# Squared ReLU of two quadrants placed behind the fourth PSUM copy of an item instead of the second

## The chip, the cores and the metric

One Trainium2 chip, one of its cores. The time is device time in microseconds (us) of one launch; the kernel before takes 3260.42 us, the median of three runs (3258.44 to 3265.19).

## The reference, cut to what matters

The program runs two transformer blocks over 1024 tokens of width 1024 in float32. The change sits in the last part of the second block, its MLP, in the first of the two products there:

```python
def squared_relu_mlp(x, w1, w2):
    hdn = jnp.square(jax.nn.relu(jnp.einsum('bld,df->blf', x, w1.astype(jnp.float32))))
    return jnp.einsum('blf,fd->bld', hdn, w2.astype(jnp.float32))
```

`x` is the layer-normed h, 1024 x 1024. The hidden width is 4096, so `w1` is 1024 x 4096.

## The kernel before, in words

Everything is kept transposed (features on the 128 partitions, tokens along the row). The hidden rows are computed in `QUADS` = 8 groups q = 0 to 7 of 512 hidden features. In each group the product with w1 is done by a fast matrix scheme of seven block products m1 = 1 to 7 instead of eight, in the order 1, 2, 6, 7, 5, 4, 3. One such block product of one group is an **item** n; there are 56 items, 0 to 55, listed as `items`. The seven items of q = 0 are plain (two passes of four 512-column matmuls). The other 49 are split once more by the same scheme, into seven **passes** m = 1 to 7 of two matmuls of 256 columns each; a float32 matmul stands in the trace as two records, so one pass is four records on line 3261.

TensorE (PE) takes the passes in the order of `PASSES`: 1(n), 7(n-1), 5(n), 2(n), 4(n-1), 6(n), 3(n), then 1(n+1), 7(n) and so on (m(n) is pass m of item n). Pass 6 adds to the PSUM bank that pass 1 wrote, pass 3 to that of pass 5, pass 7 to that of pass 6, and pass 4 to the same one again. Each therefore waits until the bank's interim value was read.

ScalarE (ACT) does these reads, on line 3298 (`Quads.copy`): t1 after pass 1, t5 after pass 5, t2 after pass 6, and c21, the finished fourth block, after pass 4. Pass 6(n) waits for t1(n), 3(n) for t5(n), 7(n) for **t2(n)**. The buffers of t1 and t5 lie in `conformer`; the one of t2 in `consts_sb` for even n and in `small_sb` for odd n.

VectorE (DVE) forms the blocks c11, c12 and c22 of an item on line 3306 (c12(n) needs t2(n) and pass 3(n), c22(n) needs pass 7(n), and pass 4(n) waits for c22(n)), and between them the sums over items on line 4425 (`combine`): U2 and C11 after item m1 = 6, U3 after 7, U4 and C22 after 5, C21 after 4, C12 after 3, then four operands T3, T1, T2, T4 of the next product. C11, C22, C21, C12 are the four quadrants of the group's hidden rows.

ScalarE also applies the activation to each quadrant, in place: a Relu (line 4253) and a Square (line 4255) over 128 x 1024 values. The keys are R11, R22, R21, R12 with the group q. `activated_after(n - 2)` gives the one that belongs to item n: R11(q) at item (q, 5), R22(q) at item (q, 3), R21(q) and R12(q) at the first two items of group q + 1. The order of ScalarE's queue is written by hand in the loop of lines 4260 to 4285, and once more in `copies_in_order`, as waits are counts of one semaphore in that order. For an item n of two levels it is t1(n), t5(n), Relu and Square, c21(n-1), t2(n); c21(n-1), which belongs to the item before, stands third, and t2(n) fourth.

GpSimd (POOL) forms the sums of weight blocks ahead of TensorE in `level_sums`: S1 (line 3324), S2 (3328), S3 (3331), S4 (3336) for a group, and s1, s3, s2, s4 of an item (lines 3344, 3345, 3347, 3349), which passes 5, 7, 6 and 3 of it wait for. They go round three buffers, so those of item n wait for pass 7 of item n-3; S2 of group q waits for the last pass of item (q-1, 3). For group 1 it also forms block sums of x (`more`, lines 3359 to 3364).

SyncE (SP) stores the activated quadrants and the operands to DRAM in `store_operand` (line 4103), waiting for the Square, in the order B11 (R11), B22 (R22), B21 (R21); in group 7 the first loads of the second product, `late.load_hidden` (3429) and `late.load_weights` (3448), stand between these stores. The second product (`LastProduct`, matmuls on line 3476) begins behind pass 4(55). DVE's `late.right_sums(0)` (lines 3534 to 3539), which reads the first loaded hidden block, stands between c11(55) and c12(55).

Of the kernel before, what the change touches and what calls it, by code (L numbers as in the profile page):

```python
# [3589 lines left out]
def attention_and_mlp(env, ring, mixers, last_units, sum_of_y, first, sums_before, first_sems):  # L3590
# [62 lines left out]
    LAST_N = len(items)  # L3653
# [14 lines left out]
    with stage(env, "mem_in", "r_added",  # L3668
# [65 lines left out]
        def combined_after(n):  # L3734

            if not 4 <= n < LAST_N:
                return []
            q, m1 = items[n]
            if m1 < 3:
                return [(name, q - 1) for name in (operands[0:2] if m1 == 1 else operands[2:4])]  # L3740
            return [(name, q) for name in combined[m1] + (operands if (q, m1) == (0, 3) else ())]

        def activated_after(n):

            return [("R" + name[1:], q) for name, q in combined_after(n) if name[0] == "C"]

        first_part = lambda n: 0 if n == 9 else 1
        late_combined = {1: (), 5: (), 6: ("U2",), 7: ("U3", "U4", "C22", "R22"), 4: ("C21", "R21", "R11"), 2: (), 3: ()}

# [80 lines left out]
        two_level = lambda n: 0 <= n < LAST_N and n not in quads.plain  # L3830
# [34 lines left out]
        def copies_in_order():  # L3865

            order = []
            for n in range(LAST_N + 1):
                if n in quads.plain:
                    order += [("p0", n), ("p1", n)]  # L3870
                else:
                    activated = [(kind, name, q) for name, q in activated_after(n - 2) for kind in ("relu", "square")]
                    order += activated * (n == 10) + [("t1", n), ("t5", n)] * two_level(n) + activated * (n != 10)
                order += [("c21", n - 1)] * two_level(n - 1)
                if n in quads.plain:
                    order += [(kind, name, q) for name, q in activated_after(n - 2) for kind in ("relu", "square")]
                order += [("t2", n)] * two_level(n)
            order += [(kind, name, q) for name, q in activated_after(LAST_N - 1) for kind in ("relu", "square")]
            return order + [("late", "first", m1) for m1 in LAST_ORDER]

        order = []
# [8 lines left out]
        order = []  # L3890
# [274 lines left out]
        @block.scalar  # L4165
        def _(act):
            def evict(dst, product, i, n=BANK):
                product.wait_done(act, i)
                product.take(nc.scalar.activation(dst, product.out(i, n), ACT.Copy), i)

            def squares(n, rows=range(8)):
                for i in rows:
                    j = 8 * n + i
                    act.wait_ge(centred, j + 1)
                    if n not in last_sq or i < 5:
                        if j >= 2:
                            act.wait_ge(sq_added, sums_until(n, i - 2))
                    nc.scalar.activation(sq_of(n, i), x_of(i, n), ACT.Square).then_inc(sq_ready, 1)

            def std(n):  # L4180
                if n in (1, 2):
                    act.wait_ge(var_done, n)
                elif n == 0:
                    early.wait(act, "var", n)
                else:
                    made.wait(act, "var", n)
                if n:
                    act.wait_ge(scaled, 8 * n)
                if n in last_sq:
                    nc.scalar.activation(rcol, var(n)[:, 0:CHUNKS], ACT.Sqrt, scale=1.0 / D, bias=env.col("eps5")).then_inc(std_ready, 1)  # L4190
                    return
                nc.scalar.activation(rstd, var(n), ACT.Sqrt, scale=1.0 / D, bias=env.col("eps5")).then_inc(std_ready, 1)

            def shifts(n, steps=range(8)):
                for at in steps:
                    i = order_in(n)[at]
                    act.wait_ge(scaled, 8 * n + at + 1)
                    xn = x_of(i, n)
                    nc.scalar.activation(xn, xn, ACT.Identity, bias=env.col(f"{names[n]}_b_2", i)).then_inc(h_ready, 1)  # L4199

            def norm(n, i):
                if i == 1:
                    squares(n)
                if i == 3:
                    std(n)
                    shifts(n)

            def expo(c):
                act.wait_ge(max_step, 2 * c + 2)
                if c >= 2:  # L4210
                    act.wait_ge(turned, c - 1)
                for h in range(HEADS):
                    ins = nc.scalar.activation(by_h(sc[c % 2])[:, h, :], by_h(scores)[:, h, :], ACT.Exp, scale=XA_SCALE,
                                               bias=mx[c % 2][:, h:h + 1], accum_out=sums[c % 2][:, h:h + 1])
                ins.then_inc(exp_ready, 1)

            def take_probs(c):
                act.wait_ge(turned, c + 1)
                t = (c % 4) * P
                nc.scalar.activation(p3[:, :, t:t + P], turned_ps.rearrange("p (j t) -> p j t", j=8), ACT.Copy  # L4220
                                     ).then_inc(probs_taken, 1)

            def weighed(h):
                for i in range(8):
                    act.wait_ge(pv_done, 8 * h + i + 1)
                    plan.take(nc.scalar.activation(half_of(env, of, i, h), plan.out(pv[h] + i), ACT.Copy), pv[h] + i)

            norm(0, 1)
            norm(0, 3)
            for i in range(8):  # L4230
                evict(half_of(env, qf, i, 0), query[0], i)
                norm(1, i)
            for i in range(8):
                evict(half_of(env, qf, i, 1), query[1], i)
                if i % 2 == 0:
                    if i:
                        take_probs(i // 2 - 1)
                    expo(i // 2)
            take_probs(3)
            weighed(0)  # L4240
            for c in range(4):
                if c:
                    take_probs(3 + c)
                expo(4 + c)
            take_probs(7)
            weighed(1)
            norm(2, 1)
            norm(2, 3)
            def squared_relu(n):
                for name, q in activated_after(n):  # L4250
                    to = {"R11": a_[q % 2], "R22": e_, "R21": d_, "R12": c_[q % 2]}[name]
                    blocks.wait(act, "C" + name[1:], q)
                    copied.mark(nc.scalar.activation(to, to, ACT.Relu), "relu", name, q)
                    copied.wait(act, "relu", name, q)
                    copied.mark(nc.scalar.activation(to, to, ACT.Square), "square", name, q)

            for n in range(LAST_N + 1):
                if n in quads.plain:
                    quads.plain_copy(act, n, "p0")
                    if n == 0:  # L4260
                        squares(3, range(4))
                    quads.plain_copy(act, n, "p1")
                    if n == 0:
                        squares(3, range(4, 8))
                    elif n == 1:
                        std(3)
                    if two_level(n - 1):
                        quads.copy(act, n - 1, "c21")
                    squared_relu(n - 2)
                    continue  # L4270
                if n == 10:
                    squared_relu(n - 2)
                if n < LAST_N:
                    quads.copy(act, n, "t1")
                    quads.copy(act, n, "t5")
                if n == 3:
                    shifts(3, range(4, 8))
                if n != 10:
                    squared_relu(n - 2)
                if two_level(n - 1):  # L4280
                    quads.copy(act, n - 1, "c21")
                if n < LAST_N:
                    quads.copy(act, n, "t2")
                if n == 2:
                    shifts(3, range(4))
            squared_relu(LAST_N - 1)
            for m1 in LAST_ORDER:
                if m1 == LAST_ORDER[-1]:
                    squares(4)
                    std(4)  # L4290
                    shifts(4)
                late.copy_first(act, m1)
            squares(5)
            std(5)
            shifts(5)
# [509 lines left out]
```

## Time and profile before

| | |
|---|---|
| median of three runs | 3260.42 us |
| profiled execution, own time | 3265.7 us |
| its span in the trace | 3263.9 us |
| mean granted TensorE clock | 0.987 |
| PE, DVE, ACT, POOL busy, share of the span | 97%, 53%, 24%, 32% |
| first product of the MLP | 2516.3 to 2887 us, its items of two levels behind group 0 from 2581 us |
| second product and end | 2887 to 3263.9 us |

A row of the timeline gives start, duration, engine, line, operation, tiles written and read, shapes, the count of instructions merged into the row, and in brackets the idle time of the engine before it and what is thought to have ended it. Matmul records overlap: their starts are one pace apart, their ends later. A row of the windows view gives the stretch, its length, the busy time of PE, of PE's weight loads (PEld), of DVE, ACT and POOL with the count of records, then the granted clock, the DMA share and GB/s. The releaser in brackets is inferred: the event that came last before the start among those that the profile connects with it.

### The profile page before, as it was taken

Reading aid. Unit: us, or ns where it says so; the run is one execution under the profiler, and the core shown is the slowest. Engines: PE = TensorE matmul, PEld = TensorE weight load, DVE = VectorE, ACT = ScalarE, POOL = GpSimd, SP = SyncE. Lnnn points to the kernel's source line nnn. Section 1 sums busy time; section 2 is a strip of 40 time slices with the busy share of each in tenths; the row PEclk is TensorE's granted clock in tenths of the full one; section 3 lists DMA queues with packets and bytes.
Section 4 is the critical chain, followed back from the end, with each engine's and each line's share of the span. In section 5 each row is a group of like instructions: output and inputs, shape, how many; then the busy total and the mean of one; then the engine's idle time right before and its main releaser. Section 6 shows DMA issues by size and latency. Waiting matters only on the chain.

```text
span 3263.9 us, 31100 instructions
## 1 busy us (share of the span) xinstructions
PE 3166.2 (97%) x11832; PEld 1832.6 (56%) x11832; DVE 1734.9 (53%) x2550; ACT 772.5 (24%) x1297; POOL 1036.0 (32%) x818
## 2 busy tenths in 40 slices
PE   8989998999999999999999999999999999999997
PEld 3446464864444444444444454544554588888886
DVE  2386976742543444444333755653124655567876
ACT  3333334321110100101222333403212344410002
POOL 0010040003342333432211000153014698865555
PEclk9999999999999999999999999999999999999998
DMA  4211101241011111112212212202112233367652
GB/s 138 65 51 40 51 19 63 66 155 64 27 44 46 52 39 39 48 42 71 71 60 71 65 52 65 65 26 90 65 49 80 103 136 136 114 222 257 220 192 91
DMA packets 185860, 273.71 MB, mean 84 GB/s; under 512 B 7665, under 2 KB 134129, under 8 KB 185201
## 3 DMA queue, kind: packets, MB, share of 16 engines
q1 hardware_dynamic: 185712, 271.72, 24.5%
q8 instruction: 96, 1.57, 0.2%
q14 instruction: 52, 0.42, 0.0%
HBM read 231.85 MB, written 39.85 MB: 83 GB/s over the span
## 4 chain that ended last, share of the span: by engine, by line
PE 83%; DVE 8%; POOL 5%; ACT 2%; issue 1%; DMA 0%; SPq 0%; DVEq 0%; POOLq 0%; ACTq 0%
PE psum L1795 22%; PE psum L181 10%; PE psum L3476 9%; PE psum L2320 8%; PE psum L402 7%; PE psum L3261 5%; PE psum L1836 3%; PE psum L4029 3%; PE psum L1824 2%; DVE arena L1337 2%; DVE arena L1335 2%; PE psum L3278 1%; PE psum L555 1%; PE psum L4006 1%; PE psum L3967 1%
## 5 line engine op out<-in xcount | busy, mean ns | idle before, releaser
L1795 PE MATMUL psum<-arena 128*128 128x512 f32 x1736 | 746.4, 592 | 1.9 <-DVE arena L2099 1.9
L1795 PEld LDWEIGHTS psum<-arena 128*128 128x128 f32 x1736 | 329.4, 190 | 417.2 <-issue 412.1
L2022 DVE TENSOR_TENSOR arena<-arena,psum 128x512 f32<-128x512 f32 x336 | 221.3, 684 | 458.7 <-PE psum L1795 275.5
L3476 PE MATMUL psum<-arena 128*128 128x256 f32 x1568 | 342.6, 382 | 0.2 <-POOL arena L3497 0.2
L402 PE MATMUL psum<-arena 128*128 128x512 f32 x768 | 337.0, 598 | 4.9 <-DVE arena L1193 4.9
L181 PE MATMUL psum<-arena 128*128 128x512 f32 x768 | 332.4, 592 | 1.5 <-ACT arena L4199 1.5
L285 POOL TENSOR_TENSOR arena<-arena 128x512 f32<-128x512 f32 (+1 forms) x190 | 220.9, 1196 | 349.8 <-DMA arena<-w_ffn_gate 164.9
L3476 PEld LDWEIGHTS psum<-arena 128*128 128x128 f32 x1568 | 299.8, 191 | 42.4 <-POOL arena L3497 0.8
L3261 PE MATMUL psum<-arena 128*128 128x256 f32 x1080 | 247.9, 383 | 13.5 <-DVE arena L3306 4.4
L402 PEld LDWEIGHTS psum<-arena 128*128 128x128 f32 x768 | 146.4, 192 | 188.7 <-issue 187.0
L2320 PE MATMUL psum<-arena 128*128 128x512 f32 x576 | 251.1, 594 | 0.0
L181 PEld LDWEIGHTS psum<-arena 128*128 128x128 f32 x768 | 145.8, 190 | 182.1 <-issue 180.6
L3261 PEld LDWEIGHTS psum<-arena 128*128 128x128 f32 x1080 | 205.2, 191 | 47.7 <-DVE arena L3306 5.5
L2320 PEld LDWEIGHTS psum<-arena 128*128 128x128 f32 x576 | 108.9, 190 | 136.1 <-issue 136.1
L4425 DVE TENSOR_TENSOR arena<-arena 128x1024 f32<-128x1024 f32 x88 | 146.4, 1664 | 13.0 <-ACT arena L3289 8.4
L1943 ACT ACTIVATE arena<-psum 128x512 f32<-128x512 f32 x22 | 13.1, 597 | 536.6 <-PE psum L1795 536.6
L4545 POOL TENSOR_TENSOR arena<-arena 128x512 f32<-128x512 f32 x75 | 98.6, 1315 | 102.3 <-DVE arena L4302 71.1
L3141 POOL TENSOR_TENSOR arena<-small_sb,consts_sb 128x512 f32<-128x512 f32 x16 | 16.2, 1042 | 324.3 <-PE psum L2398 169.6
L2140 POOL TENSOR_TENSOR arena<-arena 128x512 f32<-128x512 f32 x42 | 53.2, 1266 | 194.7 <-ACT arena L1925 194.5
L1836 PE MATMUL psum<-arena 128*128 128x512 f32 x256 | 112.5, 592 | 0.0
L4029 PE MATMUL psum<-arena 128*128 128x512 f32 x224 | 97.0, 593 | 0.9 <-DVEq L241 0.9
L3494 POOL TENSOR_TENSOR arena<-arena 128x512 f32<-128x512 f32 x28 | 45.4, 1622 | 139.7 <-PE psum L3476 41.5
(536 smaller groups left out, 4175.5 us busy)
## 6 DMA issues: line engine op xcount, KB each, us to landing
arena<-w_in SPq DMA_DIRECT2D x42, 1024.0 KB, 5.3
arena<-mlp_w SPq DMA_DIRECT2D x72, 512.0 KB, 6.9
arena<-mlp_w SPq DMA_DIRECT2D x8, 2048.0 KB, 8.5
mlp_hidden_T<-arena SPq DMA_DIRECT2D x32, 512.0 KB, 2.6
arena<-mlp_hidden_T SPq DMA_DIRECT2D x16, 1024.0 KB, 5.4
arena<-w_out SPq DMA_DIRECT2D x12, 1024.0 KB, 5.2
mlp_hidden_B<-arena SPq DMA_DIRECT2D x24, 512.0 KB, 2.6
arena<-mlp_hidden_B SPq DMA_DIRECT2D x12, 1024.0 KB, 5.5
```

The source lines that it names most:

```text
L181: mm = nc.tensor.matmul(self.out(i, x.shape[1]), part, x, start=(kk == 0), stop=(kk == self.kt - 1))
L285: return g.tensor_tensor(to[:, 0:kn, :], block_of(*a), block_of(*b), op)
L402: mm = nc.tensor.matmul(ps, slot(u)[:, k, m * P:(m + 1) * P], hn(k, h), start=(k == 0), stop=(k == KD - 1))
L1795: mm = nc.tensor.matmul(ps, left, right, start=(k == 0), stop=(k == kn - 1))
L1836: mm = nc.tensor.matmul(ps, raw(v)[:, k, m * P:(m + 1) * P], half_of(env, N0, k, h), start=(k == 0), stop=(k == KD - 1))
L2022: return v_.tensor_tensor(dst, dst, tiles.ps(*key), op)
L2320: mm = nc.tensor.matmul(ps, slot(n)[:, k, m * P:(m + 1) * P], x_half(k, h), start=(k == 0), stop=(k == KD - 1))
L3261: mm = self.env.nc.tensor.matmul(self.ps(n, m), left[:, k, :], right[:, k, :], start=(m in (1, 5, 2) and k == 0), stop=(k == 1), skip_grou ...
L3476: mm = self.env.nc.tensor.matmul(ps[:, 256 * r:256 * r + 256], left[:, s, r * P:(r + 1) * P], right[:, s, :], start=(first and s == 0 and ...
L4029: mm = nc.tensor.matmul(ps, left, mix_right[m](k), start=(k == 0), stop=(k == 3))
L4425: blocks.mark(v_.tensor_tensor(to, one, two, op), name, q)
L4545: fin(pool, nc.gpsimd.tensor_tensor(dst, dst, src, ALU.add), sem, value)
```

## The change

Two of the four activations of a group, R11 and R22, are taken from behind t5(n) and put behind t2(n), for every item of two levels but item 10. That is R11(q) at item (q, 5) and R22(q) at item (q, 3) for q = 1 to 7: items 11, 13, 18, 20, 25, 27, 32, 34, 39, 41, 46, 48, 53 and 55, fourteen pairs of Relu and Square. R21 and R12, group 0 and all the instructions themselves stay.

```diff
+        def activated_late(n):
+
+            return [key for key in activated_after(n - 2) if key[0] in ("R11", "R22") and n != 10 and two_level(n)]
+
...
                 else:
-                    activated = [(kind, name, q) for name, q in activated_after(n - 2) for kind in ("relu", "square")]
+                    activated = [(kind, name, q) for name, q in activated_after(n - 2) if (name, q) not in activated_late(n)
+                                 for kind in ("relu", "square")]
                     order += activated * (n == 10) + [("t1", n), ("t5", n)] * two_level(n) + activated * (n != 10)
                 order += [("c21", n - 1)] * two_level(n - 1)
...
                 order += [("t2", n)] * two_level(n)
+                order += [(kind, name, q) for name, q in activated_late(n) for kind in ("relu", "square")]
...
-            def squared_relu(n):
-                for name, q in activated_after(n):
+            def squared_relu(keys):
+                for name, q in keys:
...
                 if n != 10:
-                    squared_relu(n - 2)
+                    squared_relu([key for key in activated_after(n - 2) if key not in activated_late(n)])
                 if two_level(n - 1):
                     quads.copy(act, n - 1, "c21")
                 if n < LAST_N:
                     quads.copy(act, n, "t2")
+                squared_relu(activated_late(n))
```

## Rows read from the trace of the kernel before

**Rows 1.** Windows view of the stretch of two-level items: busy time by engine, clock
```profile
2604.00:2886.00 282.00, 271.74 (x1233) 235.07 (x1233) 164.47 (x208) 115.65 (x230) 240.71 (x206) 0.99 0.35 132
```
**Rows 2.** Waits of PE, 2500 to 2900 us: us in total, times, longest
```profile
PE psum L3261 <- ACT small_sb L3298: 4.0, 2, 3.0
PE psum L3261 <- POOL consts_sb L3349: 3.0, 2, 1.5
PE psum L3261 <- POOL arena L3349: 3.0, 2, 1.5
```
**Rows 3.** Timeline of PE: the pace, a stall at item 25, the two at item 55
```profile
2651.64 12.25 PE L3261 MATMUL psum<-arena 128*128 128x256 f32 x56
2663.72 1.03 PE L3261 MATMUL psum<-small_sb,consts_sb 128*128 128x256 f32 x4
...
2688.61 5.34 PE L3261 MATMUL psum<-arena 128*128 128x256 f32 x24
2695.45 7.14 PE L3261 MATMUL psum<-arena 128*128 128x256 f32 x32 [1.49 <-POOL consts_sb L3349]
...
2883.40 1.10 PE L3261 MATMUL psum<-arena 128*128 128x256 f32 x4 [1.03 <-ACT small_sb L3298]
2886.00 1.13 PE L3261 MATMUL psum<-arena 128*128 128x256 f32 x4 [1.50 <-DVE arena L3306]
```
**Rows 4.** Timeline of ACT at item 25: Relu, Square, t2(25)
```profile
2692.61 1.06 ACT L4253 ACTIVATE arena<-arena 128x1024 f32<-128x1024 f32 x1 [2.55 <-DVE arena L4425]
2693.70 1.06 ACT L4255 ACTIVATE arena<-arena 128x1024 f32<-128x1024 f32 x1
...
2694.93 0.38 ACT L3298 ACTIVATE small_sb<-psum 128x256 f32<-128x256 f32 x1
```
**Rows 5.** Timeline of POOL near item 25: s3(25), S4(3), s4(27)
```profile
2681.28 0.73 POOL L3345 TENSOR_TENSOR arena<-arena 128x256 f32<-128x256 f32 x1
...
2688.16 3.33 POOL L3336 TENSOR_TENSOR arena<-arena 128x1024 f32<-128x1024 f32 x1
...
2694.64 0.72 POOL L3349 TENSOR_TENSOR consts_sb<-arena,consts_sb 128x256 f32<-128x256 f32 x1
```
**Rows 6.** Timeline of DVE near item 25: C11(3), U3(3), c22(25)
```profile
2689.54 3.04 DVE L4425 TENSOR_TENSOR arena<-arena 128x1024 f32<-128x1024 f32 x1
...
2695.68 1.22 DVE L4425 TENSOR_TENSOR arena<-arena 128x1024 f32<-128x1024 f32 x1
2696.81 0.42 DVE L3306 TENSOR_TENSOR arena<-psum,conformer 128x256 f32<-128x256 f32 x1
```
**Rows 7.** Timeline of all engines at item 11
```profile
2598.64 3.69 PE L3261 MATMUL psum<-arena 128*128 128x256 f32 x16 [1.87 <-DVE arena L3306]
...
2604.77 0.38 ACT L3298 ACTIVATE small_sb<-psum 128x256 f32<-128x256 f32 x1
2604.85 0.73 POOL L3344 TENSOR_TENSOR consts_sb<-arena 128x256 f32<-128x256 f32 x1
...
2605.29 2.05 PE L3261 MATMUL psum<-arena 128*128 128x256 f32 x4 [2.96 <-ACT small_sb L3298]
...
2608.76 2.35 POOL L3336 TENSOR_TENSOR arena<-arena 128x1024 f32<-128x1024 f32 x1
```
**Rows 8.** Windows view behind the stall of item 11: the granted clock
```profile
2604.55:2611.37 6.82, 6.08 (x14) 4.88 (x15) 2.41 (x4) 1.25 (x5) 6.66 (x7) 0.50 0.19 77
```
**Rows 9.** Timeline of DVE at item 55: first late right sum, c22(55)
```profile
2880.78 1.43 DVE L3534 TENSOR_TENSOR arena<-arena 128x512 f32<-128x512 f32 x1
...
2885.53 0.42 DVE L3306 TENSOR_TENSOR arena<-psum,conformer 128x256 f32<-128x256 f32 x1
```
**Rows 10.** Timeline of SP: the first two hidden loads, behind the store of B11(7)
```profile
2870.26 1.27 SPq L3429 DMA_DIRECT2D arena<-mlp_hidden_B  x2
```
**Rows 11.** DMA view: issues by tile, KB each, us from issue to landing
```profile
arena<-mlp_hidden_B SPq DMA_DIRECT2D x12, 1024.0 KB, 5.5
```
**Rows 12.** The page, costliest groups: the matmuls of the second product
```profile
L3476 PE MATMUL psum<-arena 128*128 128x256 f32 x1568 | 342.6, 382 | 0.2 <-POOL arena L3497 0.2
```

More of the change, by code:

```diff
@@ L4268, in _ @@
                         quads.copy(act, n - 1, "c21")
-                    squared_relu(n - 2)
+                    squared_relu(activated_after(n - 2))
                     continue
                 if n == 10:
-                    squared_relu(n - 2)
+                    squared_relu(activated_after(n - 2))
                 if n < LAST_N:
@@ L4278, in _ @@
                 if n != 10:
-                    squared_relu(n - 2)
+                    squared_relu([key for key in activated_after(n - 2) if key not in activated_late(n)])
                 if two_level(n - 1):
@@ L4283, in _ @@
                     quads.copy(act, n, "t2")
+                squared_relu(activated_late(n))
                 if n == 2:
                     shifts(3, range(4))
-            squared_relu(LAST_N - 1)
+            squared_relu(activated_after(LAST_N - 1))
             for m1 in LAST_ORDER:
```

## Prediction, made before the changed kernel was run

> **What bounds the kernel now.** I first read the windows view of the stretch that the change touches. PE is busy 271.74 of 282.00 us, POOL 240.71, DVE 164.47, ACT only 115.65 [rows 1]. So the stretch is TensorE's, and a change of ScalarE's order can give back no more than PE's stalls there. Second, PE's waits: 4.0 us in two waits are put down to an ACT copy into `small_sb` (t2 of an odd item), 6.0 us in four to POOL's line 3349 [rows 2]. Third, the timeline, to find which pass waited. Counting passes and copies off in the order of the code, the first two are pass 7(11) and pass 7(55), and the four marked POOL are pass 7 of items 25, 32, 39 and 46, the (q, 5) items of q = 3 to 6. A pass 7(n) waits for s3(n) of POOL and for t2(n) of ACT.
>
> For item 25 the rows decide which. s3(25) was made at 2681.28 + 0.73 = 2682.01 us, 13.4 us early; the sum that ended last, at 2694.64 + 0.72 = 2695.36, is s4(27), which item 25 does not read [rows 5]. t2(25) ended at 2694.93 + 0.38 = 2695.31, and PE started at 2695.45, 0.14 later [rows 3, 4]. At item 11, where the view itself names ACT, the same two ends are 2605.15 and 2605.29, also 0.14 apart [rows 7]. So I read all four POOL labels as t2 arriving late: Relu and Square of R11 started at 2692.61, when C11(3) was there, and c21 and t2 stood behind them [rows 4]. C11(3) was late because DVE took 3.04 us for it, beside POOL's S4(3) at 3.33 us [rows 5, 6]; the same forms take 1.22 and 2.35 us elsewhere [rows 6, 7].
>
> **The four stalls of items 25, 32, 39, 46.** The pace is (2663.72 - 2651.64) / 56 = 0.2157 us a record, 0.863 us a pass [rows 3]. The six passes (24 records) from 2688.61 are issued by 2693.79; pass 7(25) came at 2695.45, 1.66 us late (the idle of 1.49 leaves out the overhang of a record's end, 0.17) [rows 3]. With the change t2(25) needs only pass 6(25), three paces before 2693.79, at 2691.2 with its end about 1.0 later, so 2692.2; plus 0.38 us of copy it is there near 2692.6, 1.2 us before PE wants it. c21(24) in front of it is ready earlier still. Removed: 1.66 us, four times: 6.6 us.
>
> What is late next? Pass 4(25) would be wanted three paces later, at 2696.38, and waits for c22(25). DVE can start c12(25) when pass 3(25) ends, near 2693.1, then does U3(3) and c22(25), 0.42 us each for the first and last. U3 costs between 1.22 and 3.04 us [rows 6], which puts the end of c22 between 2695.2 and 2697.0: no stall, or one of 0.6 us. U3 moves from a time when POOL had just ended s4(27) into that group's 256-column sums (0.72 to 0.73 us each [rows 5]), not beside a long one like S4, so I take no stall and keep 4 x 0.6 = 2.5 us for the range. The Trainium skill (SBUF, State Buffer, section "Who interferes with whom") says that a DVE instruction with two SBUF inputs and a GpSimd one reading SBUF lock each other out for a whole instruction; the rows of C11 and S4 agree (3.04 and 3.33 against 1.22 and 2.35), and by it U3 waits at most one such short sum, which also leaves no stall and the sum as it is.
>
> **The same pair where it stands now.** Relu and Square take 1.06 us each, 2.2 together [rows 4]. Behind t2(n) they hold up t1(n+1), t5(n+1). t2(n) ends 0.4 us after pass 6(n); t1(n+1) is ready two paces, 1.7 us, after it, so t1 is held by about 2.6 - 1.7 = 0.9 us. Pass 6(n+1), which waits for it, comes four paces (3.45 us) after pass 1(n+1); less 0.17 and 0.38 that is a slack of 2.9. t5(n+1) is ready two paces later than t1 and is not held. So: hidden. At the eight other items (13, 18, 20, 27, 34, 41, 48, 53) PE had no such wait, so nothing is removed and, by this slack, nothing added.
>
> **Item 11.** Pass 7(11) was wanted at 2598.64 + 16 x 0.2157 = 2602.09 and came at 2605.29 [rows 7], 3.2 us late. The change removes this wait, but the next one stands right behind it: pass 5(12) needs s1(12), which POOL ended at 2604.85 + 0.73 = 2605.58 [rows 7]. Before, pass 5(12) followed one slow pass (2 x 0.863) behind 2605.29, at 2607.0. The gain there is 1.3 us; if DVE's U3(1), now some 2.4 us earlier, collides with POOL's work ahead of s1(12), as C11 with S4 at about 1 us, it is 0.3. The second matter is the clock: behind this stall it stood at 0.50 for 6.82 us, that is 1.2 GHz instead of 2.4 [rows 8], worth 3.4 us at most. With the change PE's idle is 2.6 to 3.6 us (from 2603.1, the end of pass 7(11), to 2605.7 or 2606.7) instead of 3.0, so I expect the clock to fall again. If it doesn't, S4(1), ended at 2608.76 + 2.35 = 2611.11 [rows 7], holds pass 1(13); before, that pass came near 2613.5 (2.5 slow passes to 2611.37, 2.5 at full pace), so the gain is at most 2.4. Item 11: 0 to 2.4, I take 0.4, as the likelier fall of the clock leaves the state of before.
>
> **Item 55, and what follows.** Pass 7(55) loses its 1.03 us, but pass 4(55) at 2886.00 waits for c22(55), which DVE ended at 2885.53 + 0.42 = 2885.95 behind the late right sums from 2880.78 [rows 3, 9]. DVE did not wait for t2(55) (ended 0.14 before 2883.40). So 0 here; two idles become one of 2.7 us. If the clock falls after it, as behind item 11, up to 3.4 us are lost at the start of the second product [rows 8].
>
> SP's queue: the Square of R11(7) can end up to 2.2 us later, since C11(7) was early, and with it the store of B11(7) and the hidden loads issued at 2870.26 [rows 10]. At 5.5 us to land [rows 11] the first is there at 2878.0 instead of 2875.8; with store and two loads sharing the queue at twice that, 2883.5. DVE wants it at 2880.78 [rows 9]. I take the first; the second costs 2.7 us. The store of B22(7) goes back 1.3 us; the weights behind it belong to the second late item, one item of 56 records (12 us) away. The second product lets PE wait only 0.2 us in all [rows 12], so what is won before it stays won to the end.
>
> **Sum.** 6.6 + 0.4 + 0 = 7.0 us. The profiled execution would take 3265.7 - 7.0 = 3258.7; it lies 5.3 us over the median of 3260.42, by no part of this stretch that I can name, so I take the difference from the median: 3253.4 us. A measurement of this kernel can tell about 0.2%, 6.5 us, from no change, and the sum is hardly more.
>
> **Rivals.** (a) The clock falls behind the joined idle of item 55: gain 3.6, 3256.8 us. For it: the fall at item 11 [rows 8]; against: idle here is a little shorter. 0.15. (b) The clock stays up at item 11, or the group runs smoother than I count: gain 9, 3251.4 us. 0.17. (c) The labels are right and POOL holds the four passes: only item 11's 0.4 is left, 3260.0 us. For it: the label, and POOL's 240.71 us [rows 1]; against: the 13.4 us by which s3(25) was early. 0.06. The Trainium skill (Perfetto Trace Analysis, section "Identifying the Most-Contended Engine") would have the engine with the highest occupancy improved first, which here is not ACT at 41%; taken alone it gives (c)'s time. (d) Slower: quadrants C11 or C22 end so late on DVE that Relu and Square, now in front of t1(n+1) and t5(n+1), hold passes 6 and 3 of the next item. It decides once Relu starts later than 0.9 us behind the end of pass 6(n) by more than the 2.0 us left of t1's slack. If DVE's pace makes that 1 us at each of the 14 items, 14 us come and 7.0 go: 3267.4 us. Against: C11(3), the latest kind, was ready at 2692.6, when t2(25) would be. 0.04.
>
> **How the numbers follow.** The forecast case has 0.58, with gains of 4.5 (6.6 less 2.5, plus 0.4) to 8.5; about two thirds of it lies above 6.5. Faster: 0.38 + 0.17 = 0.55. Slower: 0.03 of (d). The rest, 0.42, is within 0.2%. The range, 3248.5 to 3258.5, takes in (a), (b), the forecast's own bounds and some us by which medians of three runs scatter (3258.44 to 3265.19), and leaves out (c) and (d).
>
> **What would show it.** After: the four waits marked POOL line 3349 are gone and POOL's times in those items are the same; t2 of the (q, 5) items ends within 0.5 us of pass 6; pass 5(12) waits for s1(12); at item 55 one DVE wait of 2.7 us; t1 of the next items is up to 0.9 us later, with no wait of PE for `conformer`. The four waits still there would prove (c), waits of PE for t1 or t5 (d), a clock of 0.50 behind 2880 us (a). The forecast is wrong if c22 of the (q, 5) items holds pass 4, or the first hidden load comes after 2880.8.

## The result, and the profile of the changed kernel

| | before | after |
|---|---|---|
| median of 22 executions each, us | 3263.31 (3257.12 to 3267.75) | 3259.06 (3253.96 to 3263.37) |
| profiled execution, us (its span) | 3265.7 (3263.9) | 3258.99 (3257.2) |
| mean granted TensorE clock in it | 0.987 | 0.988 |

The ratio is 0.9987, with a 95% interval of 0.9981 to 0.9993: the kernel is 4.2 us faster, 0.13%, where 7.0 us were forecast. That is inside the 0.2% which the prediction called no change, and the time, 3259.06 us, lies 0.6 us above its range. The kernel before, in 22 executions, has 3263.31 us and not the 3260.42 of three. So of the 5.7 us between forecast and result 2.9 us come from the base and 2.8 us from the gain. The two profiled executions are single ones; four of each kernel are compared further down, and they differ among themselves.

The page of the changed kernel, first its busy times, then two of the costliest groups of instructions:

```profile
span 3257.2 us, 31100 instructions
PE 3163.5 (97%) x11832; PEld 1832.1 (56%) x11832; DVE 1733.1 (53%) x2550; ACT 772.6 (24%) x1297; POOL 1040.0 (32%) x818
...
L3261 PE MATMUL psum<-arena 128*128 128x256 f32 x1080 | 244.7, 380 | 6.4 <-DVE arena L3306 5.7
...
L3476 PE MATMUL psum<-arena 128*128 128x256 f32 x1568 | 344.4, 383 | 0.8 <-POOL arena L3497 0.8
```

PE's waits in the changed kernel, 2500 to 2900 us (total, times, longest), against [rows 2]:

```profile
PE psum L3261 <- DVE arena L3306: 5.7, 4, 2.8
PE psum L3261 <- POOL consts_sb L3344: 3.3, 1, 3.3
PE psum L3261 <- POOL arena L3364: 0.7, 1, 0.7
PE psum L3261 <- POOL arena L3347: 0.5, 1, 0.5
```

The four waits marked line 3349 are gone, and so are both on `small_sb`. What stands instead is a wait on line 3344 at item 11 and a longer one on DVE at item 55. The windows view of the changed kernel gives the touched stretch, the idle time ahead of pass 4(55) and what follows it (length, busy us of PE, weight load, DVE, ACT, POOL, then granted clock, DMA share, GB/s):

```profile
2604.00:2877.00 273.00, 267.10 (x1229) 232.88 (x1230) 161.29 (x207) 115.77 (x228) 245.09 (x206) 1.00 0.36 135
2874.01:2876.77 2.76, 0.00 (x2) 0.00 (x1) 2.67 (x5) 1.08 (x2) 0.00 (x0) 1.00 0.47 166
2877.71:2881.12 3.41, 3.41 (x9) 2.71 (x9) 2.16 (x3) 2.02 (x3) 0.00 (x0) 0.50 0.97 321
```

The stretch that took 282 us [rows 1] takes 273, at a clock of 1.00 throughout. But behind pass 4(55) the clock stood at 0.50, that is 1.2 GHz, for 3.41 us. Last, PE's timeline in the changed kernel at items 11, 24 to 25, and 55, for [rows 3, 7]:

```profile
2598.74 4.56 PE L3261 MATMUL psum<-arena 128*128 128x256 f32 x20 [1.87 <-DVE arena L3306]
2606.59 1.13 PE L3261 MATMUL psum<-arena,consts_sb 128*128 128x256 f32 x4 [3.29 <-POOL consts_sb L3344]
...
2686.31 12.25 PE L3261 MATMUL psum<-arena 128*128 128x256 f32 x56
2698.40 1.03 PE L3261 MATMUL psum<-arena,consts_sb 128*128 128x256 f32 x4
...
2868.67 5.34 PE L3261 MATMUL psum<-arena 128*128 128x256 f32 x24
2876.77 1.19 PE L3261 MATMUL psum<-arena 128*128 128x256 f32 x4 [2.76 <-DVE arena L3306]
2877.75 2.77 PE L3476 MATMUL psum<-arena 128*128 128x256 f32 x6
```

PE goes through items 24 and 25 in 56 records without a gap, where it had stopped for 1.49 us before. Seen by PE's starts, the changed kernel is ahead by 0.5 us at pass 5(12) (2606.59 against 2607.13) and by 2.5 us at pass 1(13) (2611.08 against 2613.55). Item 18 then gives back 0.7 (an idle of 0.5 us for DVE), item 20 gains 0.6, and each of items 25, 32, 39 and 46 adds 1.7. The lead is 9.23 us at pass 4(55) (2886.00 against 2876.77), 7.5 behind the slow clock and 6.7 at the end, after a POOL wait of 0.8 us in the second product.

### The profile page after: what moved, and what is told of

Same layout as the page of the kernel before. It is cut to its first block, busy times and chain, and to the rows that moved or that the text cites. A ratio compares the mean times of both kernels' runs of the same rounds, so it can differ in the third digit from the quotient of the medians.

```text
span 3257.2 us, 31100 instructions
## 1 busy us (share of the span) xinstructions
PE 3163.5 (97%) x11832; PEld 1832.1 (56%) x11832; DVE 1733.1 (53%) x2550; ACT 772.6 (24%) x1297; POOL 1040.0 (32%) x818
## 4 chain that ended last, share of the span: by engine, by line
PE 87%; DVE 8%; POOL 2%; ACT 2%; issue 1%; DMA 0%; SPq 0%; DVEq 0%; POOLq 0%; ACTq 0%
PE psum L1795 22%; PE psum L181 10%; PE psum L3476 9%; PE psum L3261 8%; PE psum L2320 8%; PE psum L402 7%; PE psum L1836 3%; PE psum L4035 3%; PE psum L1824 2%; DVE arena L1337 2%; DVE arena L1335 2%; PE psum L555 1%; PE psum L3278 1%; PE psum L4012 1%; PE psum L3973 1%
```

## The experiments

### The change once more

The changed kernel again, to see which parts of the above come back. The experiments ran on three chips, and each ratio is against the kernel before on the same chip.

> The changed kernel once more, beside its parts. Theory A (the four waits of pass 7 at items 25, 32, 39, 46 are all that is gained, 1.7 us each, and the clock of TensorE decides the rest): 6.8 us gained at the four in any trace; behind the joined idle of 2.8 us at item 55 the granted clock falls to 0.50 in most executions, for 3.4 or 6.8 us, at 1.7 to 3.4 us of loss; the median is 4 to 5 us under that of the kernel before. Theory B (the joined idle costs nothing, and the median's smaller gain comes from many small waits that the traces of two executions don't show): no fall of the clock behind item 55 in this trace, and waits of PE in the stretch that add up to 2 us or more beyond those of items 11 and 55.

Measured: 3258.31 us, median of 12 executions, ratio 0.9986 (0.9978 to 0.9995) against 3262.38 of 35. The four waits are gone again, item 11 waits 3.29 us for line 3344 with the clock up. The joined idle of item 55 is there, but no fall of the clock followed. This is a window of the repeated kernel, columns as above:

```profile
2873.92:2880.00 6.08, 6.08 (x28) 5.38 (x29) 3.85 (x5) 4.15 (x5) 1.34 (x1) 1.00 0.97 330
```

So the loss behind item 55 comes in some executions only. The expectation that the clock falls there in most executions missed in this trace; the median is 4.1 us lower, within the 4 to 5 us expected.

### R11 alone, R22 alone, and four of R11's places

The change moves R11 in seven items and R22 in seven. Three kernels take it apart, each by one line of the changed kernel:

```diff
         def activated_late(n):
-            return [key for key in activated_after(n - 2) if key[0] in ("R11", "R22") and n != 10 and two_level(n)]
# R11 alone
+            return [key for key in activated_after(n - 2) if key[0] == "R11" and n != 10 and two_level(n)]
# R22 alone
+            return [key for key in activated_after(n - 2) if key[0] == "R22" and n != 10 and two_level(n)]
# R11 at the four items whose waits were marked POOL
+            return [key for key in activated_after(n - 2) if key[0] == "R11" and n in (25, 32, 39, 46)]
```

> Only R11 is moved (items 11, 18, 25, 32, 39, 46, 53); R22 stays where it was. Theory A: the four waits are gone, and item 55 has its two idles (1.0 and 1.5 us) with a pass between them as in the kernel before, so the clock stays up there: 1.5 to 3 us faster than the changed kernel, 6 to 8 us faster than before. Theory B: the same as the changed kernel within 0.5 us.

> Only R22 is moved (items 13, 20, 27, 34, 41, 48, 55). Theory A: the four waits of 1.5 us stand as before, item 11 as before, item 55 has one idle of 2.8 us with a fall of the clock in most executions: 0 to 3 us slower than the kernel before. Theory B: within 0.5 us of the kernel before. If R22's seven places had a gain of their own it would be 1 us or more faster than before.

> Only R11 of groups 3 to 6 is moved (items 25, 32, 39, 46). Theory A: exactly these four waits go, 1.66 us each, 6.6 us in the trace; items 11 and 55 are as before, with whatever the clock does there: 6 to 7 us faster than before, the same as with R11 moved everywhere within 1 us. If item 11 had a part in the gain, this one is slower than R11 alone by 0.5 to 2 us. If the rival of the prediction holds (POOL made the four waits), nothing is gained.

| | median us | ratio to before | stretch, us |
|---|---|---|---|
| R11 alone | 3257.86 | 0.9981 (0.9972 to 0.9989) | 281.06 |
| R22 alone | 3261.82 | 0.9998 (0.9989 to 1.0006) | 286.72 |
| four of R11 | 3258.64 | 0.9986 (0.9977 to 0.9994) | 281.25 |
| whole change, again | 3258.31 | 0.9986 (0.9978 to 0.9995) | 280.98 |

"Stretch" is, here and below, from PE's start of pass 2(11) to its start of pass 4(55). In the first two profiled executions it is 290.25 us before (2595.74 to 2886.00) and 280.93 after (2595.84 to 2876.77). PE's waits with R22 alone, 2500 to 2900 us:

```profile
PE psum L3261 <- DVE arena L3306: 5.4, 4, 2.8
PE psum L3261 <- POOL arena L3349: 3.0, 2, 1.5
PE psum L3261 <- ACT small_sb L3298: 3.0, 1, 3.0
PE psum L3261 <- POOL consts_sb L3349: 1.5, 1, 1.5
```

and with R11 moved at the four items alone:

```profile
PE psum L3261 <- ACT small_sb L3298: 4.0, 2, 3.0
PE psum L3261 <- DVE arena L3306: 3.9, 3, 1.9
```

The second fence settles the label. Relu and Square of ScalarE moved behind t2 in four items, nothing of POOL's order changed, and all four waits put down to POOL went (the kernel before never shows fewer than two of them in the traces below). Item 11 and item 55 waited as before (3.0 and 1.0 us on `small_sb`). Those four places have the same ratio as the whole change, and R22's seven places show no gain. They only turn the 1.0 us of ACT at item 55 into a longer wait on DVE. R11 alone keeps item 55 as it was and has the lowest ratio of the four, though the intervals overlap.

Several of the expectations missed in size. R11 alone was to be 6 to 8 us faster than before and 1.5 to 3 us faster than the whole change; by the medians it is 4.5 and 0.45 us. That is Theory B of its expectation, the same as the changed kernel within 0.5 us, so this pair doesn't show that the joined idle of item 55 costs anything. The four places alone were to give 6 to 7 us and gave 3.7. With R22 alone the joined idle of 2.75 us stood at item 55, and the clock stayed up behind it.

The first fence held a surprise: three waits of line 3349, not four. R22 alone leaves R11 at its old place, so by the prediction item 25's wait had no reason to be missing.

### The kernel before, three times more

No edit; one execution each.

> The kernel before, unchanged, for one more trace of it. Its trace that the prediction read is of one execution 3.3 us over the median of 35. Theory A (that trace is typical but for the clock at item 11): from pass 2(11) to pass 4(55) about 288.6 us if the clock falls for 3.4 us at item 11 (290.25 where it fell for 6.8), with all four waits of 1.5 us in front of pass 7 of items 25, 32, 39 and 46. Theory C (the four waits hang on how far DVE and POOL have drifted against PE when group 3 begins, and other executions miss some of them; the run with R22 alone moved missed that of item 25): one to four of them missing, 1.7 us less for each, 283 to 287 us. Then the change has less to take away than that trace shows.

> The same once more, since the question is how much one execution differs from the next. Theory A: 288.6 or 290.3 us from pass 2(11) to pass 4(55), four waits. Theory C: fewer waits, 283 to 287 us.

> The kernel before for a fourth trace. Two of three had four waits of pass 7 and 290.3 us, one had three and 286.4. Theory: the first wait (item 25) is there only where the clock fell for 6.8 us at item 11, since only then C11(3) starts behind S4(3) on the shared way into SBUF and takes 3.04 us instead of 1.22. So 290.3 us with a fall of 6.8 us, or 286.4 us with one of 3.4 us; any other pairing speaks against it.

PE's waits in the first of them, in which item 25's wait is missing:

```profile
PE psum L3261 <- ACT small_sb L3298: 4.0, 2, 3.0
...
PE psum L3261 <- POOL arena L3349: 3.0, 2, 1.5
PE psum L3261 <- POOL consts_sb L3349: 1.5, 1, 1.5
```

and in the third, in which those of items 25 and 39 are:

```profile
PE psum L3261 <- POOL arena L3349: 1.5, 1, 1.5
PE psum L3261 <- POOL consts_sb L3349: 1.5, 1, 1.5
```

The second has all four. Four traces of the kernel before thus show 4, 3, 4 and 2 of these waits. The timeline of the third execution of before tells them apart: first on DVE U2(5) and C11(5) at item 39, where there was no wait, and U2(6) and C11(6) at item 46, where there was; then S4(5) and S4(6) on POOL.

```profile
2769.09 1.22 DVE L4425 TENSOR_TENSOR arena<-arena 128x1024 f32<-128x1024 f32 x1
...
2770.82 1.22 DVE L4425 TENSOR_TENSOR arena<-arena 128x1024 f32<-128x1024 f32 x1
...
2811.76 1.67 DVE L4425 TENSOR_TENSOR arena<-arena 128x1024 f32<-128x1024 f32 x1
...
2813.68 3.04 DVE L4425 TENSOR_TENSOR arena<-arena 128x1024 f32<-128x1024 f32 x1
...
2770.85 3.41 POOL L3336 TENSOR_TENSOR arena<-arena 128x1024 f32<-128x1024 f32 x1
2812.30 3.33 POOL L3336 TENSOR_TENSOR arena<-arena 128x1024 f32<-128x1024 f32 x1
```

Where U2 is over before S4 starts and C11 starts 0.03 us before S4, C11 takes 1.22 us and S4 pays (3.41). Where U2 is still running when S4 starts, S4 takes 3.33 us, C11 starts 1.38 us after S4 and takes 3.04 us, Relu and Square come late, and PE waits 1.5 us for t2. Every group q = 3 to 6 of the four traces has one form or the other, the long C11 in each case with the wait (13 times) and the short one without it (3 times). The Trainium skill (SBUF, State Buffer, section "Who interferes with whom") has the engine that issued first keep the other out by an exclusive lock. The trace agrees: the long C11(6) ends 1.09 us after S4(6), nearly its whole 1.22 us, and S4's extra 1.0 us in this form fits a wait for U2, which ran for 1.13 us more after S4's start. The prediction set S4's 3.33 us against C11; by the lock C11, which started later, can't be its cause. The two forms differ by more than a hundredth of a microsecond: U2 starts 1.76 us before S4 in the one and 0.54 us before it in the other.

The clock behind item 11 differs too. It stood at 0.50 for 6.8 us in two of the four traces of before and for 3.4 us in the other two. Both facts show in the stretch: 286.43, 290.30 and 284.64 us, beside 290.25 of [rows 1]'s execution. The expectation of the third tied item 25's wait to the length of the slow clock at item 11. For that item it holds: C11(3) takes 3.04 us in the two traces with 6.8 us of slow clock and 1.22 us in the two with 3.4 us. In the changed kernel, four traces of it, C11(3) takes 3.04 us in the one with 6.8 us and 1.22 us in the three others. R22 alone fits too: 3.4 us, and 1.22 us for C11(3), so no wait at item 25. The count of waits thus depends on the clock. That a PE which is 1.7 us later brings DVE and POOL together in the other order is the likely reason, argued and not shown. For the number it missed: expected were 286.4 us, and it took 284.64 with one wait fewer than in the first repetition, that of item 39, which the clock at item 11 doesn't explain. Behind item 55 the clock fell in one of the four, the first repetition:

```profile
2879.56:2882.96 3.40, 2.84 (x7) 2.30 (x8) 0.72 (x3) 2.50 (x3) 0.00 (x0) 0.50 0.96 311
```

### The changed kernel, twice more

> The changed kernel for a third trace of it; of two so far the clock fell behind item 55 in one. Theory (the clock's falls differ between executions and cost the changed kernel part of what it won): from pass 2(11) to pass 4(55) 280.9 to 281.0 us if the clock stays up at item 11; if it falls there, up to 2 us more. The idle in front of pass 4(55) is 2.75 us in any case, and behind it the second product starts at 0.50 for 3.4 us, 1.7 us lost, in about half of the executions.

> The same for a fourth trace: 281 us in the stretch, idle of 2.75 us at item 55, a fall of the clock behind it in about half of the executions. Rival (the fall in one trace was chance that the joined idle has no part in): no fall here nor in the third.

The stretch took 280.95 and 282.88 us. The expectation was a fall behind item 55 in about half of the executions; it came in both. In the second the clock fell at both places. Windows of that execution:

```profile
2603.09:2609.90 6.81, 5.58 (x13) 4.51 (x14) 0.42 (x1) 0.44 (x2) 6.65 (x8) 0.50 0.20 79
2876.15:2879.56 3.41, 3.10 (x7) 2.53 (x8) 0.73 (x2) 2.45 (x3) 0.00 (x0) 0.50 0.95 270
```

Taken together, four traces of each kernel:

| | before | after |
|---|---|---|
| waits for t2 at items 25, 32, 39, 46 | 4, 3, 4, 2 | none |
| slow clock at item 11, us | 6.8, 3.4, 6.8, 3.4 | 0, 0, 0, 6.8 |
| stretch, us | 290.25, 286.43, 290.30, 284.64: mean 287.9 | 280.93, 280.98, 280.95, 282.88: mean 281.4 |
| traces with a slow clock behind item 55 | 1 | 3 |
| from pass 4(55) to the last matmul, mean us | 367.6 | 369.0 |

The stretch gains 6.5 us in the mean, and 1.4 us of it are given back behind pass 4(55). That leaves 5.1 us by traces, where the medians say 4.2. That the joined idle makes the fall more likely is suggested and not shown: with the traces of the parts, the clock fell behind the joined idle in three of five (not with R22 alone), and behind the two split idles in one of seven.

### The late right sums moved behind c22(55)

If the joined idle at item 55 is what now lets the clock fall, DVE's late right sums are to blame: they stand between c11(55) and c12(55), ahead of c22(55), which pass 4(55) waits for [rows 9]. The changed kernel with the sums directly behind c22(55) on DVE (and the same in the list of orders):

```diff
+                if n == LAST_N:
+                    late.right_sums(dve, 0)
...
-                    elif n == LAST_N - 1:
-                        late.right_sums(dve, 0)
```

> The changed kernel with DVE's late right sums of the second product's first item taken from between c11(55) and c12(55) and put behind c22(55). Theory: DVE's 3.3 us of these sums are what holds pass 4(55), so the joined idle of 2.8 us at item 55 shrinks to under 0.5 us and the clock can't fall behind it; pass 6 of the first late item comes 3.5 us after its start, by when the sums are made, or waits up to 1 us. 2 to 3 us faster than the changed kernel in the trace, 2 to 4 in the median. Rival (the late product waits for the sums as long as pass 4(55) did): a wait of 2 us or more on line 3476, and no gain.

Measured: 3257.44 us, median of 7 executions (3251.64 to 3257.99), ratio 0.9974 (0.9963 to 0.9986). PE's timeline at item 55 of this kernel:

```profile
2869.11 5.34 PE L3261 MATMUL psum<-arena 128*128 128x256 f32 x24
2875.64 1.13 PE L3261 MATMUL psum<-arena 128*128 128x256 f32 x4 [1.19 <-DVE arena L3306]
2876.61 3.62 PE L3476 MATMUL psum<-arena 128*128 128x256 f32 x16
```

The idle is 1.19 us instead of 2.76, and in this trace the clock didn't fall behind it (it did at item 11, for 3.4 us). The second product doesn't wait for the sums: PE has no wait on line 3476, so the rival is refuted. I had expected less than 0.5 us of idle: I overlooked that C21(7), 1.22 us on DVE, still stands ahead of c22(55). That is a miss in size; the direction holds. It is the lowest ratio of all kernels tried. Its interval overlaps that of the changed kernel, which wasn't measured beside it, and one trace can't show that the clock stays up more often, so it is perhaps better and not shown to be.

### The same, with POOL's sums of x behind item 12's weight sums

At item 11 the next one late is s1(12) on POOL, behind the sums for B22. Those were moved one item back, on top of the last kernel:

```diff
-        more_after = {10: "T4", 11: "B22"}
+        more_after = {10: "T4", 12: "B22"}
```

> As the one before it, and POOL's block sums of x for B22 put behind the weight sums of item 12 instead of before them, so that s1(12) is made some 7 us earlier. If POOL's s1(12) is all that holds pass 5(12) in the changed kernel (3.3 us idle), this idle goes or shrinks to under 1 us, pass 1(13) is held by S4(1), which ends when it did, and 1 us is gained at pass 1(13) at most; the clock has less reason to fall. 0 to 2 us faster than the one before it.

Measured: 3255.07 us, median of 12 (3254.29 to 3264.05), ratio 0.9978 (0.9969 to 0.9987): by the ratio no better than the last one, where 0 to 2 us were expected. PE and POOL of this kernel at items 12 and 13, and a window behind it:

```profile
2615.96 1.65 PE L3261 MATMUL psum<-arena 128*128 128x256 f32 x3 [4.71 <-POOL arena L3336]
...
2611.36 1.27 POOL L3364 TENSOR_TENSOR arena<-arena 128x512 f32<-128x512 f32 x1
2612.59 3.32 POOL L3336 TENSOR_TENSOR arena<-arena 128x1024 f32<-128x1024 f32 x1
...
2616.00:2619.40 3.40, 3.40 (x8) 2.77 (x9) 0.00 (x0) 0.38 (x1) 3.32 (x5) 0.50 0.00 0
```

The wait for s1(12) went, and one of 4.71 us for S4(1) came, since S4(1) now runs beside DVE (3.32 us instead of 2.35) and ends at 2615.91. So in this trace the new order moved the wait to another pass and made it longer (4.71 us instead of 3.29), and the clock fell all the same.

### S4 in two halves, in the kernel before

If C11's 3.04 us are time locked out by one long instruction of POOL, two halves of it should let DVE in between them, with nothing of ScalarE's order changed:

```diff
-                g_.tensor_tensor(s4, a12, s2, ALU.subtract)
+                g_.tensor_tensor(s4[:, 0:2], a12[:, 0:2], s2[:, 0:2], ALU.subtract)
+                g_.tensor_tensor(s4[:, 2:4], a12[:, 2:4], s2[:, 2:4], ALU.subtract)
```

> The kernel before, with POOL's S4 of each group made by two instructions of half the size. Theory (S4 started just before C11 and kept DVE out for the rest of its 2.35 us; C11 late, so Relu and Square late, so t2 late): C11 of groups 4 to 6 takes 1.8 us or less instead of 3.04, and the waits of 1.5 us of pass 7 of items 32, 39 and 46 go or shrink below 0.6 us, with ScalarE's order as before; 2 to 5 us faster than before. Rival (the waits come from ScalarE's order alone, whatever C11 takes): they stay at 1.5 us.

Measured: 3258.69 us, median of 11, ratio 0.9989 (0.9980 to 0.9998). Item 32 of this kernel: POOL's halves, C11(4) on DVE, t2 on ACT, pass 7 on PE.

```profile
2726.09 2.25 POOL L3336 TENSOR_TENSOR arena<-arena 128x512 f32<-128x512 f32 x1
...
2727.47 1.96 DVE L4426 TENSOR_TENSOR arena<-arena 128x1024 f32<-128x1024 f32 x1
...
2731.77 0.38 ACT L3298 ACTIVATE consts_sb<-psum 128x256 f32<-128x256 f32 x1
...
2732.29 1.10 PE L3261 MATMUL psum<-arena 128*128 128x256 f32 x4 [0.44 <-ACT consts_sb L3298]
```

C11 takes 1.96 us instead of 3.04 (expected was 1.8 at most), and the waits of items 32, 39 and 46 shrink to 0.44, 0.40 and 0.42 us. So POOL has a part in the wait after all, but by another road than the label says: its S4 holds DVE's C11, C11 holds Relu, Relu holds t2. With a shorter wait, the profile now names ACT. The rival, by which the waits stay at 1.5 us whatever C11 takes, is refuted. The chain is confirmed from its far end, and this edit alone gains about as much as the change (the intervals overlap). Item 25 tells nothing here: its clock was slow for 3.4 us only, and in that case C11(3) is short anyway.

## Why the prediction missed, step by step

The mechanism of the main term was right, and the time fell out of the range by the sizes. Three steps failed: the base, 2.9 us too low; what follows item 55, put at nothing, where 1.4 us are lost in the mean; and the count of waits, four, where it is 3.25 in the mean (1.2 us). The clock at item 11 erred the other way.

**Which engine holds the four passes.** Right. The labels said POOL, the two ends 0.14 us apart said t2. Moving R11 at just these items removed the waits; case (c), chance 0.06, is refuted.

**What is removed at each.** The size per wait was right: 1.7 us in PE's starts against 1.66. The count failed: "1.66 us, four times: 6.6 us". It took one trace for the kernel. Four traces show 4, 3, 4 and 2 waits, 3.25 in the mean, which is 5.4 us. The rows of that one trace already held both values of the form of C11, 1.22 and 3.04 us [rows 6], and I used them only for U3.

**What is late next in those items.** Right. The changed kernel at item 25 on ACT (t2(25), Relu, Square, t1(26)):

```profile
2689.96 0.38 ACT L3298 ACTIVATE small_sb<-psum 128x256 f32<-128x256 f32 x1 [0.48 <-PE psum L3261]
2690.24 1.05 ACT L4259 ACTIVATE arena<-arena 128x1024 f32<-128x1024 f32 x1
...
2692.29 0.37 ACT L3298 ACTIVATE conformer<-psum 128x256 f32<-128x256 f32 x1
```

and on DVE and POOL: c12(25), U3(3), c22(25), then C11(4) of item 32 with S4(4):

```profile
2690.90 0.42 DVE L3306 TENSOR_TENSOR arena<-psum,small_sb 128x256 f32<-128x256 f32 x1 [2.14 <-PE psum L3261]
2691.24 1.71 DVE L4432 TENSOR_TENSOR arena<-arena 128x1024 f32<-128x1024 f32 x1
2692.87 0.41 DVE L3306 TENSOR_TENSOR arena<-psum,conformer 128x256 f32<-128x256 f32 x1
...
2729.81 3.04 DVE L4432 TENSOR_TENSOR arena<-arena 128x1024 f32<-128x1024 f32 x1
...
2728.43 3.35 POOL L3336 TENSOR_TENSOR arena<-arena 128x1024 f32<-128x1024 f32 x1
```

t2 follows pass 6 within 0.5 us. U3(3) takes 1.71 us, between the bounds and low, and c22(25) makes no pass wait. At item 25 of this execution C11(3) took 1.22 us, so the test is item 32: C11(4) is as long as before, 3.04 us beside S4(4), but no pass waits, as t2 now stands ahead of Relu.

**Items without a wait, and t1 and t5 behind the pair.** Right. R22 alone has 0.9998, and PE waits nowhere for t1 behind the moved pair (one wait of 0.5 us in some traces of both kernels stands ahead of item 10); case (d) is refuted.

**Item 11.** The wait that follows was right: pass 5(12) for s1(12), 0.54 us ahead of before, between the 0.3 and 1.3 that I gave. The clock was wrong: "I expect the clock to fall again", with 0.4 us of gain. It stayed up in three of four traces after, with S4(1) holding pass 1(13). The gain is then 2.5 us against a trace of before with 6.8 us of slow clock, at the upper bound of 2.4 that I gave, and 1.2 us against one with 3.4 us. Over the four traces of each kernel it is 1.2 us in the mean, 0.8 more than forecast. The one trace with the fall has the clock that I forecast: the stretch is 290.25 and 290.30 us before, 282.88 after, a gain of 7.4 us against 7.0. Part of this agreement is luck: item 11 gave nothing there, not 0.4, and 0.6 us came from a wait at item 20 that the sum left out.

**Item 55, and what follows.** "So 0 here" was right for the wait: one idle of 2.76 us. For the clock the step failed: rival (a) got 0.15, and its fall came in three of four traces, against one of four before. Its price was too high: 3.41 us at half the clock cost 1.7, not "up to 3.4". Two falls more in four traces make 0.85 us in the mean. That "what is won before it stays won to the end" failed too: the second product waits for POOL's line 3497 for 0.8, 0.2, 0.7 and 0.3 us in the four traces after, against 0.2 us in one trace of before and none in the others, 0.45 us more in the mean. Together that is 1.3 of the 1.4 us lost behind pass 4(55). The first hidden load made nothing wait. The measured gain, 4.2 us, is nearer to (a)'s 3.6 than to the 7.0 of the forecast, but not by (a)'s sum.

**The base.** "I take the difference from the median" of three executions. That median was 2.9 us too low, the largest single error. Had the forecast stood against 3263.31, its 7.0 would have given 3256.3.

**The balance.** 7.0 less 1.2 for the missing waits, plus 0.8 at item 11, less 0.1 at items 18 and 20, less 1.4 behind pass 4(55) makes 5.1 us by four traces each; the medians of 22 give 4.2. The last 0.9 us isn't placed: executions of one kernel range over 9 to 11 us, so four traces don't carry a mean to that point. What stays open besides: what decides in a given execution whether the clock falls behind the same idle; and why item 39's pair of C11 and S4 came in one order in one trace of before and in the other in three.

## What to carry to other kernels

The releaser that a wait is labelled with can be an engine that finished at about that time and was not needed: compare each input's own end with the start of the waiting pass (here 13.4 us against 0.14 us), and test by moving the suspected instructions alone. A gain read as "so many waits by so much" holds for one execution; where a wait hangs on which of two engines starts first, take several traces of the unchanged kernel before multiplying. And when several short idles of PE are joined into a longer one at the same place, give a fall of the clock its price and a chance of its own, and look for the instruction that could be moved out of the joined idle.

## What the runs showed of the hardware that I had not expected

Alone, the sums on 128x1024 f32 take 1.22 us on DVE and 2.35 us on POOL. Where DVE's started 0.03 us first, it took its 1.22 us and POOL's took 3.41. Where POOL's started 1.38 us first, DVE's took 3.04 us; POOL's 3.33 us there holds a wait for the DVE sum before it. With POOL's sum in two halves (1.27 us alone, 2.25 us each beside DVE), DVE's takes 1.96 us.

The granted clock doesn't follow from the length of the idle just before it. With R11 at its old place at item 11 it fell behind idles of 2.95 to 2.96 us there in seven traces of seven, for 3.4 us or for 6.8. Behind a longer idle of 3.29 us at the same place (a shorter one of 1.87 us stood ahead of both) it fell in two of six: one of the four traces of the changed kernel, and the one with the late right sums moved, but not with R11 alone. Behind 2.75 us joined at item 55 it fell in three of five, and behind 1.03 and 1.50 us split by one pass in one of seven. Part of the scatter of this kernel goes with the clock: by the mean granted clock of an execution, 54 of before have 3267.4 us at 0.987 and 3259.5 at 0.990, and 34 of after have 3260.8 at 0.988 and 3256.4 at 0.990.
